# The seam between sequence blocks of a hybrid decoder, reordered on five engines

## The chip, the cores and the metric

The program runs on all 8 cores of one Trainium2 chip, each core on its own data. The metric is the device time of the slowest core in microseconds (us). Engines: PE is TensorE (matrix multiply), DVE is VectorE, ACT is ScalarE, POOL is GpSimd, SP is SyncE, which here only starts DMAs.

## The reference, cut to what matters

The reference is a trunk of 2 layers, each a token-mixing part with two gated parallel branches and then a feed-forward part (FFN). Per core: one prompt of 2048 tokens, and 64 tokens of sampling (16 sequences of 4). The width is 1024.

```python
xn = RMSNorm(x)
q, k, v, u, g = split(xn @ w_in)            # 512 | 128 | 128 | 512 | 2 x 1024
# attention: 8 query heads on 2 key heads, window of 128 keys, QK-norm, ALiBi, a sink logit per head
# S5: h[t] = a * h[t-1] + B u[t] (complex, diagonal, 32 groups x 64 states); y = gelu(Re(C h) + D u)
ssm = y * sigmoid(y @ w_glu + b_glu)
mixed = sigmoid(g_attn) * (attn @ w_attn_o) + sigmoid(g_ssm) * (ssm @ w_ssm_o)
x = x + mixed @ w_out
x = x + relu(RMSNorm(x) @ w_up) ** 2 @ w_down
```

## The kernel before, in words

Activations are transposed: channels on the 128 partitions, tokens along the free dimension. X (float32) holds all 2112 tokens in 8 tiles of 128 channels. The mixing part walks over four blocks b of tokens: b = 0, 1, 2 have 512 tokens, b = 3 has 576 in two pieces of 256 and 320. The FFN follows over all tokens. With two layers l there are 8 blocks, g = 4l + b, and six **seams** from one block to the next (b = 0 to 1, 1 to 2, 2 to 3, in either layer). The first block, l = 0 and b = 0, is called `first`; it has an order of its own.

Each engine has its own written-out program (`pe_program`, `act_program`, `dve_program`, `pool_program`, `sp_program`), and semaphores tie them. The order within an engine is fixed by hand. On PE a block runs so:

- the units k, q0 to q3 (8 matmuls each), each followed by a small sum of squares of the unit before (`stat`), then v
- eight heads h: `values(h)` and `scores(h + 2)`, and with them the tile `out` number h of the block before (w_out, 8 matmuls, into the residual), which reads GA
- eight tiles `ga` (attention gate), each followed by a sum of squares of another block, with the S5 products `ssm_y` (states to outputs) and `ssm_x` (inputs to states) between them
- eight tiles `ao` (w_attn_o, 4 matmuls each), four tiles `u` of the next block, six tiles `gs` (S5 gate)
- four tiles `glu`, then gs6, so0 to so3 (w_ssm_o, 4 matmuls each), `ssm_x(b + 1, 0)`, so4 to so6, gs7, so7

A matmul tile of 512 tokens fills one of PE's eight PSUM banks. `dense` (L839) claims the bank, that is, it waits until the reader of its last content is through. BANK says which bank each tile takes, UNIT_BANKS (L270) the same for the units. Banks 2 and 3 serve scores and `stat`, 6 and 7 the S5 products, 4 to 7 the values.

ACT evaluates: Tanh for the gates, Exp of scores (`exps`), logarithms and exponentials for the denominators and the norms (`root`, `rs`), Gelu of the S5 outputs (`gelu`) and squares for the sums. Sigmoids are done by tanh, so a gated product is (tanh + 1) * tile. DVE forms those products (`mixa` for the attention branch into GA; into the small tiles TX for the S5 branch), the S5 scan in pieces that `step` hands out between other work, the mask on scores (`mask`), norms and residuals. TX lies in the same memory as RSq1 that `root` writes, so `root(0)` of the next block waits for `mix_done`, which counts the additions of TX into GA. POOL does these eight additions a block (`mix`, L2061), and in order with them all weight loads: each is 512 KB into one of 6 ring slots, and waits until the chunk 6 places earlier in LOADS is used up. In layer 0 the first load of a chunk reads float32 weights (wa) and SP writes the bf16 tile back to DRAM (wab, `keep`); later loads read wab.

The S5 branch has its own layout: u of the next block (in R2) goes by 16 small DMAs into UP (`turn_u`, half from SP, half from POOL), and the outputs come back by 16 such DMAs from UP into UY after the fourth `gelu` of the block. `glu` reads UY; DVE then writes the gated product over UY, and so the first of its four writes waits until the last glu tile is done.

## Time and profile before

| what | value |
|---|---|
| median of 3 runs | 1982.08 us (1974.76 to 2001.88) |
| profiled execution, own time | 1980.72 us |
| its span on the slowest core (core 1) | 1979.6 us |
| spans of the 8 cores | 1965.5 to 1979.6 us |
| mean granted TensorE clock of the cores | 0.952 to 0.957 |
| PE, DVE, ACT, POOL busy | 91%, 56%, 36%, 31% of the span |

All the profile's rows come from core 1 of that one execution; times in them are microseconds from the start of the span, durations marked ns are nanoseconds. L1234 is a line of the kernel. As helpers record most instructions, L677 is every dense matmul, L1447 every `tt` and L1450 every `stt` of DVE. An idle time in square brackets is the time in which the engine did nothing just before the row, with what released it.

### The profile page before, as it was taken

The numbers are of one execution on the slowest core, as the hardware profiler recorded it, in microseconds if no ns is written. First come the engines' busy times: TensorE is split into PE (matmuls) and PEld (weight loads), VectorE is DVE, ScalarE is ACT, GpSimd is POOL, SyncE is SP. The second block draws the span as 40 slices with busy tenths as digits, with TensorE's granted clock in tenths as the row PEclk, the third lists the DMA queues.
The fourth block names the chain that finished last, engine by engine and source line by source line (L and its number), as shares of the span: only waits on it lengthen the run. The fifth ranks groups of instructions, "written<-read, shape, count | busy, mean of one in ns | idle before, by whom it ended". The sixth has DMA issues, their size and how long they took to land.

```text
span 1979.6 us, 33170 instructions; the slowest of 8 cores (1965.5 to 1979.6 us)
## 1 busy us (share of the span) xinstructions
PE 1792.9 (91%) x10878; PEld 994.8 (50%) x10878; DVE 1107.4 (56%) x2010; ACT 720.8 (36%) x1226; POOL 609.4 (31%) x825
## 2 busy tenths in 40 slices
PE   4667898989999999999997889898899999999998
PEld 1533444546645555565544444444575555555554
DVE  6563838476474557643456567584748544433434
ACT  6452646454421221213234555454652111111121
POOL 3003233230333443434322151515123333333332
PEclk9589999998888999999998899999999999999999
DMA  9618743453452245654103243444436211222214
GB/s 235 169 33 184 207 134 109 122 126 107 95 115 43 38 78 89 86 86 75 23 22 107 80 134 107 121 124 128 118 105 127 35 31 24 41 44 43 44 22 176
DMA packets 85252, 187.36 MB, mean 95 GB/s; under 512 B 34400, under 2 KB 37600, under 8 KB 85024
## 3 DMA queue, kind: packets, MB, share of 16 engines
q0 software_dynamic: 43056, 143.78, 33.0%
q1 hardware_dynamic: 42032, 41.47, 7.1%
q8 instruction: 94, 1.54, 0.3%
q14 instruction: 70, 0.57, 0.1%
HBM read 214.17 MB, written 36.73 MB: 127 GB/s over the span
## 4 chain that ended last, share of the span: by engine, by line
PE 74%; DVE 8%; ACT 7%; issue 6%; DMA 3%; POOL 2%; SPq 1%; DVEq 0%; ACTq 0%; POOLq 0%
PE PS L677 67%; PE PS L687 2%; ACT a_PT L1223 1%; ACT a_RSq L1256 1%; ACT a_RSq L1255 1%; DMA a_UY<-a_UP 1%; PE PS L713 1%; ACT a_Xc L1088 1%; DVE a_Ma L1447 1%; DMA wr<-wab 1%; POOL a_UY L2044 1%; DVE a_R L1447 1%; DVE a_Mb L1447 1%; POOL a_GA L2066 1%; DVE XN L1450 1%
## 5 line engine op out<-in xcount | busy, mean ns | idle before, releaser
L677 PE MATMUL PS<-XN,wr 128*128 128x512 bf16 (+3 forms) x3536 | 648.6, 339 | 35.9 <-DVE XN L1450 13.4
L1447 DVE TENSOR_TENSOR X<-X,PS 128x512 f32<-128x512 f32 (+1 forms) x640 | 377.9, 594 | 468.4 <-PE PS L677 458.0
L677 PEld LDWEIGHTS PS<-XN,wr 128*128 128x128 bf16 x3536 | 349.8, 100 | 294.1 <-issue 62.2
L677 PE MATMUL PS<-b_H,wr 128*128 128x512 bf16 (+1 forms) x2560 | 477.5, 344 | 5.0 <-DVE X L1447 4.7
L2086 POOL TENSOR_TENSOR b_H<-b_R 128x512 bf16<-128x512 bf16 (+1 forms) x320 | 294.1, 920 | 583.2 <-ACT b_R L1380 559.8
L1380 ACT ACTIVATE b_R<-PS 128x512 bf16<-128x512 f32 (+1 forms) x320 | 167.2, 523 | 741.9 <-PE PS L677 732.4
L677 PEld LDWEIGHTS PS<-b_H,wr 128*128 128x128 bf16 x2560 | 248.3, 98 | 219.8 <-issue 22.5
L677 PE MATMUL PS<-b_XN,wr 128*128 128x512 bf16 x1024 | 229.7, 383 | 0.0
L2006 POOL DMA_DIRECT2D wr<-wab x154 | 82.2, 536 | 474.8 <-PE PS L677 301.6
L677 PEld LDWEIGHTS PS<-b_XN,wr 128*128 128x128 bf16 x1024 | 100.9, 99 | 119.4 <-issue 9.5
L677 PE MATMUL PS<-a_GA,wr 128*128 128x512 bf16 (+2 forms) x640 | 125.9, 349 | 3.8 <-DVE a_GA L1447 2.9
L2066 POOL TENSOR_TENSOR a_GA<-a_GA,a_RSq 128x512 bf16<-128x512 bf16 (+1 forms) x64 | 75.0, 1185 | 68.6 <-DVE a_RSq L1450 67.4
L677 PE MATMUL PS<-a_UY,wr 128*128 128x512 bf16 (+2 forms) x352 | 76.4, 370 | 20.1 <-DMA a_UY<-a_UP 12.4
L1094 ACT ACTIVATE SQ<-X 128x512 bf16<-128x512 f32 (+1 forms) x128 | 79.5, 637 | 37.8 <-DVE X L1450 25.4
L677 PE MATMUL PS<-a_R,wr 128*128 128x256 bf16 (+1 forms) x448 | 80.8, 341 | 7.5 <-DVE a_R L1450 4.9
L1450 DVE SCALAR_TENSOR_TENSOR a_UY<-a_RSq,a_UY 128x512 bf16<-128x512 bf16 x24 | 15.0, 686 | 129.8 <-PE PS L677 129.8
L677 PEld LDWEIGHTS PS<-a_GA,wr 128*128 128x128 bf16 x640 | 60.5, 100 | 53.1 <-issue 9.1
L1670 DVE TENSOR_TENSOR_SCAN a_Xc<-MAGT,a_Ma 128x512 bf16<-128x512 f32 x64 | 82.7, 1307 | 3.8 <-DVE a_Ma L1447 0.8
L1447 DVE TENSOR_TENSOR a_Ma<-a_Xc,PH 128x1024 bf16<-128x1024 bf16 x64 | 44.8, 701 | 62.9 <-ACT a_Xc L1088 62.8
L687 PE MATMUL PS<-SQ,oned 128*128 128x512 bf16 (+2 forms) x160 | 51.6, 375 | 29.2 <-ACT SQ L1094 22.7
L1450 DVE SCALAR_TENSOR_TENSOR XN<-X,par,RS 128x512 bf16<-128x512 f32 (+1 forms) x96 | 77.3, 839 | 0.7 <-DVE X L1447 0.5
L1306 ACT ACTIVATE a_GA<-PS,par 128x512 bf16<-128x512 f32 (+1 forms) x80 | 48.9, 613 | 59.6 <-PE PS L677 59.5
(211 smaller groups left out, 1756.8 us busy)
## 6 DMA issues: line engine op xcount, KB each, us to landing
wr<-wab POOLq DMA_DIRECT2D x154, 512.0 KB, 4.4
wr<-wf POOLq DMA_DIRECT2D x64, 512.0 KB, 7.1
wr<-wa POOLq DMA_DIRECT2D x22, 512.0 KB, 10.4
wab<-wr SPq DMA_DIRECT2D x22, 512.0 KB, 11.7
wab<-wa POOLq DMA_DIRECT2D x22, 512.0 KB, 7.4
yt<-X SPq DMA_DIRECT2D x3, 2048.0 KB, 7.7
X<-xt SPq DMA_DIRECT2D x2, 2048.0 KB, 31.4
X<-xt SPq DMA_DIRECT2D x1, 2304.0 KB, 19.4
```

The costliest lines, as they stand in the source:

```text
L677: mm = pe.matmul(out, lhsT=lh, rhs=rh, start=(i == 0), stop=(i == m))
L687: mm = pe.matmul(PSUM[:, bank, 0:wd], lhsT=oned[:, :], rhs=SQ[piece % 2][:, o:o + wd], start=(piece == 0), stop=(piece == 7))
L713: mm = pe.matmul(PSUM[:, 7, 32 * s:32 * s + 32], lhsT=BXS[l][c][:, s, :], rhs=CD[:, c, 32 * s:32 * s + 32], start=(c == 0), stop=(c == 1))
L1094: act.activation(out=SQ[piece % 2][:, 0:wd], in_=X[:, piece, c0:c0 + wd], func=AF.Square).then_inc(sq_done, 1)
L1306: act.activation(out=GA[:, i, o:o + wd], in_=PSUM[:, BANK[b, "ga", i, si], 0:wd], func=AF.Tanh, scale=0.5, bias=p_col(P_BG, l, 16, i)).the ...
L1380: act.activation(out=B["R%d" % (j % 2)][:, 0:wd], in_=PSUM[:, i % 3, 0:wd], func=AF.Relu).then_inc(relu_done, 1)
L1447: return dve.tensor_tensor(out=out, in0=a, in1=b, op=o)
L1450: return dve.scalar_tensor_tensor(out=out, in0=a, scalar=s, in1=b, op0=o0, op1=o1)
L1670: dve.tensor_tensor_scan(out=Xg[:, c, :], data0=mt, data1=Ma[:, c, :], initial=0.0, op0=ALU.mult, op1=ALU.add).then_inc(g_done, 1)
L2006: pool.dma_start(out=WR[li % RING][:, :], in_=src).then_inc(w_in[li % RING], 16)
L2066: pool.tensor_tensor(out=GA[:, i, o:o + wd], in0=GA[:, i, o:o + wd], in1=T[:, 0:wd], op=ALU.add).then_inc(mix_done, 1)
L2086: pool.tensor_tensor(out=B["H%d" % (x % 2)][:, j, 0:wd], in0=R[:, 0:wd], in1=R[:, 0:wd], op=ALU.mult).then_inc(hf_done, 1)
```

## The change

For blocks b = 0, 1, 2 of both layers, unless said otherwise:

- **Additions.** The eight additions of the S5 branch into GA go from POOL to DVE: product i, then addition i - 1. Of the pieces of the next block's scan two (after product 3 and after product 6) stay between them, two go ahead of the glu products (not in `first`).
- **Gated product.** Not in `first`: it is written to R2 in place of UY, so it doesn't wait for the last glu tile, but for u of the next block to have left R2 (`up_in`). So tiles read R2.
- **S5 outputs earlier.** `ssm_y`, `gelu` and `ssm_x(b, 3)` move ahead by a ga tile or more, and the fourth `ssm_y` from u1 to ao2. DVE finishes the whole fourth scan ahead of `mixa(0)`.
- **State input.** `ssm_x(b + 1, 0)` and ACT's copy of it go ahead of glu (not in `first`).
- **Gates.** Seven gs tiles lie ahead of glu instead of six, gs7 directly behind glu, so0 to so7 after it.
- **Output tiles.** In blocks 1 and 2 out0 goes between the units q1 and q2, out1 ahead of scores(1), and out(h + 2) in head h; ga0 goes ahead of values(7). Residuals follow one head ahead. The PSUM banks of units, so and out are dealt anew.
- **POOL's queue.** The DMAs from UP to UY and from u to UP are started ahead of loads that wait for later tiles: only the loads up to gs2 (in `first` gs3, in b = 3 glu) lie ahead, gs3, glu and so0 between the two, so1 and the next block's behind. SP's write-backs in `first` are gs3 and glu ahead of its own UY DMAs.

```diff
--- before.py
+++ after.py
...
-    return 8 if b == 3 else 6
+    return 8 if b == 3 else 7
...
-    return [("gs", 6)] + [("so", i) for i in range(7)] + [("gs", 7), ("so", 7)]
+    return [("gs", 7)] + [("so", i) for i in range(8)]
...
             if x:
                 yield (b, "st", x - 1, 0)
+            if b in (1, 2) and x == 2:
+                yield (b - 1, "out", 0, 0)
...
-            yield from tiles(b - 1, "out", range(8))
+            yield from tiles(b - 1, "out", range(1 if b < 3 else 0, 8))
...
-                banks[b, "out", i, 0] = i % 2
+                banks[b, "out", i, 0] = i % 2 if b == 2 else (i - 1) % 2 if i else 5
         for d, key in enumerate(order):
-            banks[key] = d % nb
+            banks[key] = (d + 2 * (b in (1, 2))) % nb
...
-UNIT_BANKS = (0, 1, 4, 5)
+def unit_bank(b, x):
+
+    if b in (1, 2):
+        return (0, 1, 4, 0, 1, 4)[x]
+    return ((1, 4, 5, 0) if b == 3 else (0, 1, 4, 5))[x % 4]
...
-    return 6 if b == 3 else 4
+    return (4, 5, 5, 6)[b]
...
-                        keep(("ga0", "ga1", "ga2", "ga3", "ao0", "ao1", "gs0", "gs1", "gs2", "glu"))
+                        keep(("ga0", "ga1", "ga2", "ga3", "ao0", "ao1", "gs0", "gs1", "gs2", "gs3", "glu"))
...
-                        keep(("gs3", "so0", "so1"))
+                        keep(("so0", "so1"))
...
+                Wo = [None] * 4
+
+                def out(h):
+
+                    if h == 0:
+                        w.wait_ge(mix_done, n.up("mix", 8))
+                    if h % 2 == 0:
+                        Wo[h // 2] = weights(8)
+                    dense((b - 1, "out", h, 0), [(cols(Wo[h // 2], h, k, 2), GA[:, k, 0:512]) for k in range(8)], 512, "res", res_done)
...
                     if x == 1 and b > 0:
                         ssm_x(b, 1)
+                    if x == 2 and b in (1, 2):
+                        out(0)
...
+                if b in (1, 2):
+                    out(1)
                 scores(b, 1, qk_base)
                 if b == 3:
                     ssm_x(b, 2)
                 for h in range(8):
+                    if b in (1, 2) and h == 7:
+                        Wg = weights(8)
+                        gate_a(0)
                     values(b, l, h)
                     if h + 2 < 8:
                         scores(b, h + 2, qk_base)
-                    if b > 0:
-                        if h == 0:
-                            w.wait_ge(mix_done, n.up("mix", 8))
-                        if h % 2 == 0:
-                            Wo = weights(8)
-                        dense((b - 1, "out", h, 0), [(cols(Wo, h, k, 2), GA[:, k, 0:512]) for k in range(8)], 512, "res", res_done)
+                    if b in (1, 2) and h + 2 < 8:
+                        out(h + 2)
+                    if b == 3:
+                        out(h)
...
-                        dense((b, "ga", i, si), [(cols(Wg, i, k, 2), XN[:, k, o:o + wd]) for k in range(8)], wd, "ga", ga_out)
+                    if i > 0 or b not in (1, 2):
+                        if i % 2 == 0:
+                            Wg = weights(8)
+                        gate_a(i)
...
-                    if i == (0 if first else 1):
+                    if i == (1 if b == 3 else 0):
                         ssm_y(0)
                     if first and i == 2:
                         ssm_x(b, 2)
-                    if i == (3 if first else 2):
+                    if i == (3 if first else 2 if b == 3 else 1):
                         ssm_y(1)
-                    if i == (5 if first else 4):
+                    if i == (5 if first else 4 if b == 3 else 3):
                         ssm_x(b, 3)
-                    if i == 7 and not first:
+                    if i == (7 if b == 3 else 4) and not first:
...
+                    if i == 2 and b < 3 and not first:
+                        ssm_y(3)
...
-                        if i == 1:
+                        if first and i == 1:
...
-                            rhs = [UY[:, k, 0:512].rearrange("p (d t c) -> p t d c", d=4, t=4) for k in range(4)]
+                            rhs = [(UY if first else R2)[:, k, 0:512].rearrange("p (d t c) -> p t d c", d=4, t=4) for k in range(4)]
...
+                if b < 3 and not first:
+                    ssm_x(b + 1, 0)
...
                         dense((b, "glu", i, si), [(cols(Wl, i, k, 4), UY[:, k, o:o + wd]) for k in range(4)], wd, "glu", glu_sig)
                 if b < 3:
-                    Wg = weights(8)
-                    gate(6)
+                    gate(7)
                 Ws = weights(4)
                 w.wait_ge(st_done, n.up("st", 4 * ns))
                 for i in range(4):
                     branch(i)
-                if b < 3:
+                if first:
                     ssm_x(b + 1, 0)
                 Ws = weights(4)
                 for i in range(4, 8):
-                    if i == 7 and b < 3:
-                        gate(7)
                     branch(i)
                 if b == 3:
...
-                    if i == (1 if first else 2):
+                    if i == (2 if b == 3 else 1):
                         gelu(0)
-                    if i == (5 if first else 3):
+                    if i == (5 if first else 3 if b == 3 else 2):
                         gelu(1)
-                    if i == 5 and not first:
+                    if i == (5 if b == 3 else 3) and not first:
                         states(g, 3)
-                gelu(2)
+                    if i == 5 and b < 3 and not first:
+                        gelu(2)
+                if first or b == 3:
+                    gelu(2)
+                if b < 3 and not first:
+                    gelu(3)
                 if b < 3:
                     for i, _ in enumerate(u_copies(l, b + 1)):
-                        if i == 1:
+                        if first and i == 1:
...
                         act.activation(out=gate_home(b, i)[:, o:o + wd], in_=PSUM[:, BANK[b, "gs", i, si], 0:wd], func=AF.Tanh, scale=0.5,
                                        bias=p_col(P_BG, l, 16, 8 + i)).then_inc(gs_out, 1)
+                if b < 3 and not first:
+                    states(g + 1, 0)
...
-                    if i == 6:
+                    if first:
...
+                if kind == "k":
+                    w.wait_ge(carried, 2 * (4 * l + b + 1))
...
-                    left = [(0, 2), (1, 1), (1, 1), (1, 1), (1, 1)]
+                    left = [(0, 3), (1, 2), (1, 1), (1, 1), (1, 1 if b == 3 else 2)]
...
+                        if b < 3 and x == 3:
+                            residual(b - 1, 0)
...
+                    if b == 3:
                         residual(b - 1, h)
+                    elif b > 0 and h < 7:
+                        residual(b - 1, h + 1)
...
-                step(l, b, 3, 3)
+                step(l, b, 3, 3 if b == 3 or first else 7)
...
+                elif not first:
+                    step(l, b + 1, 0, 2)
+                    w.wait_ge(up_in, n.at("up") + 128)
+                    w.wait_ge(up_in2, n.at("up") + 128)
                 for i in range(4):
                     for si, (o, wd) in enumerate(subs):
                         x = n.up("glu")
                         w.wait_ge(glu_sig, x)
-                        if b < 3:
+                        if b < 3 and not first:
+                            stt(R2[:, i, 0:512], SG4[i], 1.0, UY[:, i, 0:512], ALU.add, ALU.mult).then_inc(st_done, 1)
+                            continue
+                        if first:
                             w.wait_ge(mm_done, num("glu", 3))
                             stt(UY[:, i, 0:512], SG4[i], 1.0, UY[:, i, 0:512], ALU.add, ALU.mult).then_inc(st_done, 1)
...
-                for i in range(8):
+                if b < 3:
+                    gs = n.at("gs")
+                    for i in range(8):
+                        w.wait_ge(gs_out, n.up("gs"))
+                        w.wait_ge(mm_done, num("so", i))
+                        w.wait_ge(mix_done, 8 * g + max(i - 1, 0))
+                        stt(TX[i % 2], gate_home(b, i)[:, 0:512], 1.0, PSUM[:, BANK[b, "so", i, 0], :], ALU.add, ALU.mult).then_inc(mixs_done, 1)
+                        if i > 0:
+                            w.wait_ge(mixs_done, gs + i)
+                            tt(GA[:, i - 1, 0:512], GA[:, i - 1, 0:512], TX[(i - 1) % 2], ALU.add).then_inc(mix_done, 1)
+                        if i in (3, 6):
+                            step(l, b + 1, 0)
+                    w.wait_ge(mixs_done, gs + 8)
+                    tt(GA[:, 7, 0:512], GA[:, 7, 0:512], TX[1], ALU.add).then_inc(mix_done, 1)
+                for i in range(8 if b == 3 else 0):
...
-                    if b < 3 and i >= 3 and i < 7:
-                        step(l, b + 1, 0)
...
-                load_to(l, b, "so1")
+                load_to(l, b, "gs3" if g == 0 else "gs2" if b < 3 else "glu")
...
-                load_to(l, b, "gs3")
+                load_to(l, b, "so0")
                 if b < 3:
                     turn_u(b + 1)
+                load_to(l, b, "so1")
+                if b < 3:
...
-                for i in range(8):
+                if b < 3:
+                    n.up("mix", 8)
+                    load_to(l, b + 1, "q1")
+                for i in range(8 if b == 3 else 0):
                     mix(i)
                     if i == 4:
-                        load_to(*((l, b + 1, "q1") if b < 3 else (l, 3, "out2")))
+                        load_to(l, 3, "out2")
```

## Rows read from the trace of the kernel before

**Rows 1.** The page: busy time, and the chain that ended last.

```profile
PE 1792.9 (91%) x10878; PEld 994.8 (50%) x10878; DVE 1107.4 (56%) x2010; ACT 720.8 (36%) x1226; POOL 609.4 (31%) x825
...
PE 74%; DVE 8%; ACT 7%; issue 6%; DMA 3%; POOL 2%; SPq 1%; DVEq 0%; ACTq 0%; POOLq 0%
```

**Rows 2.** Windows: window, length, busy (xinstructions) of each engine, clock, DMA share, GB/s.

```profile
1202.20:1224.70 22.50, 21.27 (x139) 11.13 (x140) 15.05 (x27) 15.13 (x23) 2.98 (x7) 1.00 0.41 117
1153.46:1182.70 29.24, 23.60 (x156) 11.94 (x157) 23.30 (x34) 16.03 (x26) 14.51 (x15) 1.00 0.34 114
1257.99:1287.51 29.52, 23.60 (x156) 11.84 (x157) 23.30 (x34) 16.29 (x28) 14.50 (x15) 1.00 0.35 117
1363.32:1392.96 29.64, 23.02 (x146) 13.79 (x146) 22.27 (x36) 14.91 (x34) 12.95 (x12) 0.94 0.35 110
188.16:218.38 30.22, 23.54 (x155) 11.93 (x156) 22.38 (x34) 16.23 (x26) 14.09 (x15) 1.00 0.93 237
293.67:322.91 29.24, 23.60 (x156) 11.83 (x157) 23.30 (x34) 16.29 (x28) 14.51 (x15) 1.00 0.33 107
397.81:426.02 28.21, 23.26 (x146) 13.90 (x147) 22.18 (x36) 14.74 (x34) 14.21 (x16) 0.94 0.43 122
```

**Rows 3.** Waits of PE over the span: total us, times, longest us.

```profile
PE PS L777 <- ACT a_PT L1223: 19.1, 23, 1.8
...
PE PS L677 <- DVE a_RSq L1450: 12.7, 10, 1.9
PE PS L677 <- DMA a_UY<-a_UP: 12.4, 5, 7.6
PE PS L777 <- ACT a_RSq L1200: 10.9, 8, 2.6
...
PE PS L677 <- DVE a_UY L1450: 6.8, 6, 1.1
```

**Rows 4.** Groups by form: POOL and DVE in the seam, then DVE at 1200:1260.

```profile
L2066 POOL TENSOR_TENSOR a_GA<-a_GA,a_RSq 128x512 bf16<-128x512 bf16 x8 | 10.9, 1376 | 6.4 <-DVE a_RSq L1450 6.4
...
L1670 DVE TENSOR_TENSOR_SCAN a_Xc<-MAGT,a_Ma 128x512 bf16<-128x512 f32 x2 | 3.4, 1692 | 0.1
...
L1670 DVE TENSOR_TENSOR_SCAN a_Xc<-MAGT,a_Ma 128x512 bf16<-128x512 f32 x4 | 4.8, 1216 | 0.2
...
L1447 DVE TENSOR_TENSOR a_Ma<-a_Ma,a_Mb 128x512 bf16<-128x512 bf16 x4 | 1.5, 421 | 0.2
```

**Rows 5.** Timeline of ACT, second seam of layer 1: start, duration, instruction, idle before.

```profile
1275.13 0.60 ACT L1200 ACTIVATE a_RSq<-PS 128x512 f32<-128x512 f32 x1 [1.08 <-POOL a_GA L2066]
```

**Rows 6.** Timelines of PE, ACT and DVE at the last head, block 1 of layer 1.

```profile
1202.19 0.27 PE L794 MATMUL PS<-a_PT,a_VTO 128*128 128x256 bf16 x1 [0.61 <-DVE a_PT L1447]
...
1204.64 1.89 PE L677 MATMUL PS<-XN,wr 128*128 128x512 bf16 x8
...
1204.95 0.67 ACT L1094 ACTIVATE SQ<-X 128x576 bf16<-128x576 f32 x1
...
1205.15 1.41 DVE L1447 TENSOR_TENSOR a_R<-PS,a_RSq 64x512 bf16<-64x512 f32 x2 [0.47 <-ACT a_RSq L1258]
...
1230.76 3.07 DVE L1450 SCALAR_TENSOR_TENSOR a_GA<-a_GA,PS 128x512 bf16<-128x512 bf16 x5
```

**Rows 7.** PE after an idle stretch, then a window of layer 0, block 3.

```profile
1060.08 3.36 PE L677 MATMUL PS<-XN,wr 128*128 128x512 bf16 x8 [4.23 <-DMA wr<-wab]
...
456.00:460.00 4.00, 2.60 (x68) 2.15 (x68) 1.04 (x3) 0.17 (x1) 0.00 (x0) 0.52 0.37 123
```

**Rows 8.** Timelines of POOL, SP and PE ahead of glu in the first block, and DMA issues.

```profile
167.02 4.37 POOL L2044 DMA_DIRECT2D a_UY<-a_UP  x8
...
164.36 5.78 SPq L618 DMA_DIRECT2D a_UY<-a_UP  x8
...
180.35 4.96 PE L677 MATMUL PS<-a_UY,wr 128*128 128x512 bf16 x16 [7.61 <-DMA a_UY<-a_UP]
...
a_UP<-a_R SPq DMA_DIRECT2D x48, 32.0 KB, 2.0
```

More of the change, by code:

```diff
@@ L885, in block @@
                 scores(b, 0, qk_base)
-                bank = UNIT_BANKS[len(units) % 4]
+                bank = unit_bank(b, len(units))
                 claim(bank)
@@ L895, in block @@
                 if b == 3:
-                    bank = UNIT_BANKS[(len(units) + 1) % 4]
+                    bank = unit_bank(b, len(units) + 1)
                     claim(bank)
```

28 lines of the change are left out of this document (13 added, 15 removed).

## The prediction

> **What bounds the kernel now.** I read the page's busy line and its chain first: PE is busy 91% of the span, and 74% of the chain that ended last is PE's own work; no other engine has more than 8% of it [rows 1]. So time is to be had only where PE stands idle or runs at a lower clock. The change touches only the mixing part, so I cut PE's time there into stretches with the view by windows. In a seam, counted from the start of so0 to scores(2) (for the seam into block 3, to scores(0)), length less busy PE is idle time: 5.6, 5.9 and 6.6 us in layer 1, 6.7, 5.6 and 5.0 in layer 0, together 35.5 us [rows 2]. Second, the list of PE's waits says which come last: 10 waits for products in TX, 12.7 us, which hold the PSUM banks; 5 waits for UY to land, 12.4 us, of which one is 7.6; 6 waits for the gated product, 6.8 us; and scores that wait for ACT, 10.9 us in 8 waits and 19.1 us in 23 [rows 3]. The last sort is mostly inside the heads, which the change leaves alone. If all that the change aims at were gone, it would be some 45 us, 2.3%. Now what it really takes.
>
> **Additions to VectorE, the so tiles and the units.** POOL's 8 additions take 1.38 us on average beside DVE's work [rows 4]. ACT's first logarithm of the next block waits for the last of them until 1275.13, which is 17.1 us after so0 started at 1257.99 [rows 5, 2]. After the change DVE does, for each tile, a product and an addition. Five products in a row take 3.07 us, so each costs 0.60 [rows 6]; an addition of this size takes 0.42 alone, some 0.08 less in a row [rows 4]; I add 0.1 for the semaphore between them: 1.04 us a tile. Two scan pieces of 1.14 each (1.216 less the same 0.08, rows 4) stay between. DVE starts 1.2 us in (a tile of four matmuls and its way out). Product 6 is then through at 1.2 + 6 x 1.04 + 1.14 + 0.7 = 9.3 us, product 7 at 11.5, the last addition at 12.2 instead of 17.1. PE needs 6.9 us for eight so tiles (half of 1.73 each; 1.73 is the eight matmuls of 1.89 less their overlap [rows 6]).
>
> - Seam 0 to 1: k and q0 get their banks; q1 is due at 11.1 and takes the bank of product 7: 0.4 idle. Scores(0) waits for ACT's logarithm as now (mean 10.9 / 8 = 1.4 [rows 3]); out0 and out1 cover the rest. 1.8 idle for 5.6 in layer 1: **3.8 saved**.
> - Seam 1 to 2 deals four banks instead of five: k takes the bank of product 6 (due 6.9, gets it at 9.3) and q0 that of product 7 (0.5). With the 1.4: 4.3 idle for 5.9 and 5.6: **1.6 and 1.3 saved**.
> - Seam 2 to 3: the second piece of k waits for product 6 (1.5), the third q piece for k's norm (0.8, then 0.4), and 1.4: 4.1 for 6.6 and 5.0: **2.5 and 0.9**.
> - The seam of `first` has two waits more. SP there writes glu's weights back before it starts its UY DMAs, and the glu load moves behind POOL's turn: so UY comes later, u leaves R2 later (1.0), and so1, now behind `turn_u` in POOL's queue, is late for so4 (2.0). 4.8 for 6.7: **1.9**.
>
> Sum: 12.0 us. The seam into block 3 shows a clock of 0.94 in 29.6 us [rows 2], so 1.8 us are lost to the clock; with fewer waits I give back half in layer 1, 0.9 (ends 0 and 3.5 with layer 0's). gs7 and the S5 input product leave the seam and are paid ahead of it, at no price but their own time. The additions add 8 x 0.34 = 2.7 us to DVE in each seam; DVE is busy 23.3 of 29.2 us there, and part of that goes: a scan beside POOL's additions takes 1.69 us instead of 1.22 [rows 4].
>
> By the Trainium skill (SBUF — State Buffer, Who interferes with whom) a VectorE instruction with two SBUF inputs and a GpSimd instruction that reads SBUF exclude each other for the whole instruction, whichever starts first. The scan row agrees in kind, with 0.48 us added; if each scan had to sit out a whole addition, as that rule allows, 1.38 us would be added to each, and the relief of the two scans in a seam would be 2.8 us of DVE time instead of 1.0. The sum above doesn't use it.
>
> **Ahead of glu.** The fourth `gelu` moves up by five ao and two u tiles, some 5 x 0.87 + 2 x 1.73 = 7.8 us. All of UY's DMAs then start in the ao tiles. The new danger is UP: PE stands at `ssm_x(b + 1, 0)` ahead of glu and needs all 16 DMAs of u. After the last u tile: 0.7 for the copy, 5.8 for eight starts (the SP row of UY), 2.0 to land [rows 8], 8.5 us, hidden by seven gs tiles, 12.1 us. If that cover were gone it would cost 8.5 a seam. So the four waits of later blocks, 12.4 - 7.6 = 4.8 us [rows 3], go. In `first` the order of SP's queue works against it: now glu's write-back ends and UY's DMAs start at 164.36, POOL's at 167.02, and glu starts at 180.35 [rows 8]. POOL can start at about 160 after the change, but loads glu only then; it lands about 175, SP's eight starts take 5.8, landing 2 to 3: glu at 183.5, of which gs6 (1.73), now ahead, is work: 1.4 lost. Net **3.4 saved**.
>
> **From glu to so0.** The product no longer waits for the last glu tile, but DVE has two scan pieces (2.0 us) first and then 4 x 0.60: it ends some 0.8 us after gs7, against 6.8 / 6 = 1.1 now [rows 3]. Five seams: **1.5 saved**.
>
> **What is late next: the last head.** In blocks 1 and 2 out6 and out7 used to stand around values(7) and ga0 behind; now ga0 alone stands ahead of it and nothing behind. The next thing on PE is the sum of squares of piece 0, which ACT does only after the last denominator, and then ssm_y(0), whose bank 6 is held by the last head until DVE's `attn(3)`. In the trace values(7) starts at 1202.19, the square is done at 1204.95 + 0.67, 3.4 us later, and attn(3) at 1206.56, 4.4 us later; today 3.5 us of out7 and ga0 fill that [rows 6]. PE has 0.65 of values and 0.4 of sums to do: idle 3.3, and 0.4 further on, against 1.2 in that stretch today [rows 2]. And ga0 takes a bank of scores(7) and waits 1.0 for `exps(7)` instead of 0.6 for the mask. 2.5 + 0.4 = 2.9 us in each of four blocks: **11.6 lost**. Such a gap can also cost clock: after 4.23 us of idle PE eight matmuls took 3.36 instead of 1.89, 1.5 us lost [rows 7, 6], the pace of 1.2 instead of 2.4 GHz. After shorter waits the heads show 1.00. Ends 0 and 6.0 us; between them I take half, **3.0 lost**.
>
> **Sum.** 12.0 + 0.9 + 3.4 + 1.5 - 11.6 - 3.0 = 3.2 us. The profiled execution took 1980.7 us (span 1979.6), 1.4 below the median of the runs. 1980.7 - 3.2 = 1977.5; I say **1977**. FFN, heads and block 0's gates: nothing, their order stays.
>
> **Rivals.**
>
> 1. The last head's gap isn't there, since PE comes to it later than I think or ACT and DVE sooner. For: in the heads DVE gets its residuals one head earlier. Against: the order on PE is plain. All 14.6 us stay: 1963. Chance 0.25.
> 2. Slower: the gap takes the clock with it for longer. Place: ga1 of blocks 1 and 2. It decides when a gap loses over (3.0 + 3.2) / 4 = 1.55 us of clock. For: in layer 0 a window of 4 us after idle PE shows 0.52, so 1.9 us lost, and it was not over there [rows 7]; twice that is 3.8 a gap, 15.2 in four for 3.0: 1989. Against: the 4.23 us wait lost only 1.5. Chance 0.2.
> 3. DVE becomes the bound of the seam, as the additions (+2.7 us) and the residual delay the norms: half of the 12.0 goes, 1983. Against: contention goes too. Chance 0.1.
>
> My forecast has 0.45. Range 1958 to 1990: both outer rivals, with their bounds (clock given back up to 3.5, half a microsecond a seam). Two per cent, about what a measurement of this kernel can tell from no change, are 1942 and 2021: none of the cases reaches them. Faster 0.05, within 0.92, slower 0.03.
>
> **What would show it.** In the windows: idle in the seams falls from 35.5 to some 24 us, least in seam 1 to 2; the wait for UY is left once, longer than 7.6 - 1.7; the first logarithm of the next block comes 12 to 13 us after so0. At the last head of blocks 1 and 2 a new wait for ACT's SQ of about 2.7 us and one for `attn(3)`, perhaps with a clock under 1.00 behind. I am wrong if PE waits for UP ahead of glu, if the last head has no gap, or if the time falls under 1958.

## The result, and the profile after

The changed kernel takes 1983.7 us in the median, beside 1983.1 for the kernel before on the same chip. Both medians take in executions in which a die ran in a slower state; of the others alone the ratio is 1.0065, 95% interval 1.0037 to 1.0093: some 13 us **slower**, though under 2%. Measured a second time it was 1.0096 (1.0081 to 1.0111). I had forecast 3 us less. The profiled execution took 1981.0 us (span 1979.9), as long as that of before; but in that of before the clock in layer 0's mixing part was lower on every core (0.873 in the mean of the eight, 0.913 after), which hides the loss. So I compare layer 1, from the first scores of block 0 to the first down projection of the FFN: 454.5 us before, 461.1 after on the profiled cores, **6.6 lost**. Over all eight cores of these executions it is 450.7 to 456.7 us before and 457.6 to 461.5 after, with medians of 453.1 and 461.1: one core by itself is good to some 3 us.

The busy line and the chain of the page, after:

```profile
PE 1779.5 (90%) x10878; PEld 989.8 (50%) x10878; DVE 1109.5 (56%) x2058; ACT 722.1 (36%) x1226; POOL 547.9 (28%) x777
...
PE 76%; DVE 9%; ACT 6%; issue 5%; DMA 2%; POOL 1%; DVEq 0%; SPq 0%; ACTq 0%; POOLq 0%
```

Against [rows 1], POOL has lost 61 us and DVE has gained 2; nothing here shows the loss. The windows do. After, layer 1: the seams into blocks 1, 2 and 3, then for block 1 scores(2) to values(7), and values(7) to ao0, and for block 2 scores(2) to values(7); columns as in rows 2:

```profile
1147.46:1175.58 28.12, 24.60 (x155) 12.37 (x156) 22.97 (x42) 14.68 (x24) 3.23 (x7) 1.00 0.35 113
1254.91:1286.79 31.88, 26.29 (x156) 12.73 (x157) 22.97 (x43) 14.72 (x26) 3.76 (x8) 0.95 0.32 99
1367.90:1391.95 24.05, 19.22 (x129) 11.89 (x130) 20.22 (x42) 13.23 (x32) 1.66 (x4) 1.00 0.30 92
...
1175.58:1198.87 23.29, 17.68 (x116) 8.75 (x117) 16.54 (x27) 12.46 (x16) 2.12 (x4) 1.00 0.37 104
1198.87:1221.55 22.68, 19.41 (x123) 10.17 (x122) 17.72 (x33) 15.15 (x23) 2.23 (x5) 0.92 0.26 80
1286.79:1311.31 24.52, 19.30 (x116) 9.35 (x117) 16.87 (x27) 12.46 (x16) 1.59 (x3) 0.93 0.32 94
```

Work has crossed the bounds of these stretches: the seams into blocks 1 and 2 lose gs7 and a state input product (2.18 us) and gain two output tiles (3.46); that into block 3 only loses 2.18; the last head loses 3.46. With that allowed for, the seams in [rows 2] go 2.4 faster, 1.1 slower and 3.4 faster; from ao0 to so0 2.1 us are gained in blocks 1 and 2 and 1.0 in block 0; the last head loses 3.65 and 3.6. And the heads, which I had put at nothing, take 23.29 instead of 19.49 us in block 1, with the same work on PE; this is their window before:

```profile
1182.70:1202.19 19.49, 17.52 (x116) 8.72 (x117) 18.13 (x31) 12.46 (x16) 1.58 (x3) 1.00 0.35 124
```

That is 3.8 us lost in block 1. In block 2 it is 5.2, of which 1.7 are clock (PE is busy for 19.3 us instead of 17.6, at 0.93). What stands in the heads is in the list of waits. PE after, total us, times, longest:

```profile
PE PS L683 <- DVE X L1482: 18.8, 16, 1.7
...
PE PS L683 <- DMA a_UY<-a_UP: 7.2, 1, 7.2
```

No such row is in [rows 3]: L1482 writing X is the **residual**, which frees the bank of an output tile. The timeline of PE and DVE in the heads of block 1 (start, duration, instruction, idle before and what ended it):

```profile
1183.61 1.89 PE L683 MATMUL PS<-a_GA,wr 128*128 128x512 bf16 x8 [1.65 <-DVE X L1482]
1191.24 1.89 PE L683 MATMUL PS<-a_GA,wr 128*128 128x512 bf16 x8 [1.65 <-DVE X L1482]
...
1180.60 0.68 DVE L1479 TENSOR_TENSOR a_R<-PS,a_RSq 64x512 bf16<-64x512 f32 x1 [1.28 <-ACT a_RSq L1283]
1182.77 0.69 DVE L1482 SCALAR_TENSOR_TENSOR X<-PS,X 128x512 f32<-128x512 f32 x1
```

The tile on PE at 1183.61 belongs to the head two ahead. There are two banks for the tiles, so it needs the residual of the tile two before it, and DVE does that at 1182.77, behind `attn` (which waits 1.28 us for ACT's denominators) and a mask. The values of the next head stand behind the tile on PE, the next denominators wait for those, and the next `attn` for these: the wait is in a loop, once for each pair of heads.

At the last head, PE after:

```profile
1202.55 0.41 PE L693 MATMUL PS<-SQ,oned 128*128 128x256 bf16 x2 [3.07 <-DVE a_R L1479]
1203.86 3.30 PE L683 MATMUL PS<-XN,wr 128*128 128x512 bf16 x8
...
1314.94 0.38 PE L693 MATMUL PS<-SQ,oned 128*128 128x512 bf16 x1 [3.02 <-ACT SQ L1119]
1315.85 3.52 PE L683 MATMUL PS<-XN,wr 128*128 128x512 bf16 x8
```

That is the gap that I expected, with its clock: eight matmuls take 3.30 and 3.52 us instead of 1.89, near the pace of 1.2 GHz.

### The profile page after: what moved, and what is told of

The parts are those of the page before. It is cut to its first block, busy times and chain, and to the rows that moved or that the text cites. A ratio compares the mean times of both kernels' runs of the same rounds, so it can differ in the third digit from the quotient of the medians.

```text
span 1979.9 us, 33159 instructions; the slowest of 8 cores (1970.0 to 1979.9 us)
## 1 busy us (share of the span) xinstructions
PE 1779.5 (90%) x10878; PEld 989.8 (50%) x10878; DVE 1109.5 (56%) x2058; ACT 722.1 (36%) x1226; POOL 547.9 (28%) x777
## 4 chain that ended last, share of the span: by engine, by line
PE 76%; DVE 9%; ACT 6%; issue 5%; DMA 2%; POOL 1%; DVEq 0%; SPq 0%; ACTq 0%; POOLq 0%
PE PS L683 69%; PE PS L693 2%; DMA wr<-wab 1%; DVE a_R L1482 1%; ACT a_RSq L1281 1%; PE PS L719 1%; ACT a_RSq L1280 1%; DVE a_Ma L1479 1%; DVE X L1479 1%; ACT a_PT L1248 1%; DVE a_R L1479 1%; DVE a_PT L1479 1%; ACT a_Xc L1113 1%; DVE XN L1482 1%; ACT a_RSq L1283 1%
## 5 line engine op out<-in xcount | busy, mean ns | idle before, releaser
L683 PE MATMUL PS<-XN,wr 128*128 128x512 bf16 (+3 forms) x3536 | 641.7, 337 | 34.8 <-DVE XN L1482 14.0
L683 PE MATMUL PS<-b_H,wr 128*128 128x512 bf16 (+1 forms) x2560 | 472.6, 342 | 6.4 <-DVE X L1479 5.8
L683 PEld LDWEIGHTS PS<-b_H,wr 128*128 128x128 bf16 x2560 | 246.7, 98 | 218.0 <-issue 10.7
L683 PE MATMUL PS<-a_R,wr 128*128 128x512 bf16 (+2 forms) x608 | 114.9, 347 | 12.7 <-DVE a_R L1482 10.4
L683 PEld LDWEIGHTS PS<-a_R,wr 128*128 128x128 bf16 x608 | 59.8, 100 | 62.5 <-issue 16.6
L1704 DVE TENSOR_TENSOR_SCAN a_Xc<-MAGT,a_Ma 128x512 bf16<-128x512 f32 x64 | 76.5, 1218 | 3.6 <-DVE a_Ma L1479 0.6
L1482 DVE SCALAR_TENSOR_TENSOR XN<-X,par,RS 128x512 bf16<-128x512 f32 (+1 forms) x96 | 78.2, 848 | 0.5 <-DVE TS L1479 0.2
L1479 DVE TENSOR_TENSOR a_R<-PS,a_RSq 64x512 bf16<-64x512 f32 x64 | 44.1, 689 | 57.0 <-ACT a_RSq L1283 55.8
L1248 ACT ACTIVATE a_PT<-PS 128x1024 bf16<-128x1024 f32 x64 | 65.0, 1016 | 19.7 <-PE PS L783 19.6
```

The costliest lines, as they stand in the source:

```text
L683: mm = pe.matmul(out, lhsT=lh, rhs=rh, start=(i == 0), stop=(i == m))
L1248: act.activation(out=PT[:, h % 2, 0:1024], in_=PSUM[:, 2:4, :].rearrange("p a c -> p (a c)"), func=AF.Exp).then_inc(exp_done, 1)
L1479: return dve.tensor_tensor(out=out, in0=a, in1=b, op=o)
L1482: return dve.scalar_tensor_tensor(out=out, in0=a, scalar=s, in1=b, op0=o0, op1=o1)
L1704: dve.tensor_tensor_scan(out=Xg[:, c, :], data0=mt, data1=Ma[:, c, :], initial=0.0, op0=ALU.mult, op1=ALU.add).then_inc(g_done, 1)
```

## The experiments

Runs 1 to 4, 5 to 7 with the changed kernel again, and 8 to 11 were each made together; between these groups ratios are compared only through the kernel before. "Stage" is layer 1 as above, on the slowest core of each profiled execution, which the rows come from; behind it stands the median of its eight cores.

| kernel | ratio to before, 95% interval | stage, us | median of cores |
|---|---|---|---|
| before | 1 | 454.5 | 453.1 |
| changed | 1.0065 [1.0037, 1.0093] | 461.1 | 461.1 |
| changed, again | 1.0096 [1.0081, 1.0111] | 461.5 | 461.2 |
| 1 residual ahead of attn | 1.0015 [1.0004, 1.0026] | 454.3 | 452.4 |
| 2 ga1 behind values(7) | 1.0060 [1.0048, 1.0073] | 458.5 | 458.2 |
| 3 output tiles back | 0.9958 [0.9943, 0.9974] | 447.3 | 447.6 |
| 4 write-back late | 1.0094 [1.0072, 1.0117] | 461.1 | 460.9 |
| 5 additions alone, on before | 0.9927 [0.9912, 0.9942] | 447.1 | 444.6 |
| 6 = 1, with out7 and ga0 behind the heads | 1.0025 [1.0015, 1.0035] | 454.2 | 454.2 |
| 7 = 3, with other banks | 0.9923 [0.9908, 0.9938] | 443.5 | 443.3 |
| 8 = 7, write-back late | 0.9867 [0.9821, 0.9912] | 444.0 | 442.5 |
| 9 = 7, additions on GpSimd | 1.0024 [0.9997, 1.0052] | 457.3 | 456.2 |
| 10 = 7, out0 ahead of scores(0) | 0.9975 [0.9946, 1.0004] | 448.0 | 447.9 |
| 11 = 7, output tiles behind the heads | 1.0184 [1.0136, 1.0232] | 471.8 | 471.3 |

**1. Residuals ahead of attn.**

```
-                    elif b > 0 and h < 7:
+                    elif b > 0 and h % 2 == 0:
                         residual(b - 1, h + 1)
...
                     filler(2 * i)
+                    if b in (1, 2) and i < 3:
+                        residual(b - 1, 2 * i + 2)
                     attn(i)
```

> The changed kernel with one edit: in blocks 1 and 2 VectorE does the residual of output tile 2i + 2 ahead of attn(i), not behind it and the mask. Theory A (two output tiles ahead with only two PSUM banks: the tile of an even head waits for a residual that stands behind attn, which waits for ScalarE's denominators): the two waits of 1.65 us in each of the four blocks go, 13 us less than the changed kernel, so a ratio of about 1.000 to the kernel before (changed kernel 1.0065). Rival B (VectorE has simply too much to do in the heads): the same work in another order, the ratio stays at 1.005 to 1.007.

Measured 1.0015, 6.8 us off the stage. The same two tiles of block 1:

```profile
1178.42 0.59 PE L683 MATMUL PS<-a_GA,wr 128*128 128x512 bf16 x2 [0.31 <-DVE X L1482]
1184.35 0.59 PE L683 MATMUL PS<-a_GA,wr 128*128 128x512 bf16 x2 [0.31 <-DVE X L1482]
```

They wait 0.31 instead of 1.65 us, and scores(2) to values(7) takes 19.9 instead of 23.3, where the kernel before took 19.5. So the wait for the residual is **shown** as the cause of all but 0.4 us of the heads' loss in this block: one line's place on an engine that isn't the bound.

**2. ga1 behind the last head.**

```
+                    if i == 0 and b in (1, 2):
+                        gate_a(1)
-                    if i > 0 or b not in (1, 2):
+                    if i > 1 or b not in (1, 2):
```

> The changed kernel with one edit: in blocks 1 and 2 the gate tile ga1 stands directly behind values(7), ahead of the sum of squares 0 and ssm_y(0). Theory (nothing covers the last head's denominators and attn(3)): of the 3.05 us gap ahead of that sum 1.7 us are filled and the slow eight matmuls behind it (3.3 to 3.5 us instead of 1.89) come back, 3 us in each of four blocks, 12 us less than the changed kernel, a ratio of about 1.0005. Rival (ScalarE is the bound of the gate tiles, since it has squares, gates, gelus and a table load there): the gap moves to the next sums, the ratio stays above 1.004.

```profile
1198.39 0.41 PE L696 MATMUL PS<-SQ,oned 128*128 128x256 bf16 x2 [1.35 <-DVE a_R L1484]
1200.85 0.64 PE L696 MATMUL PS<-SQ,oned 128*128 128x256 bf16 x2 [1.38 <-ACT SQ L1124]
```

A tile of 1.73 us was put in, and 2.73 of the 3.07 us are still waited for, now in two pieces. The stage gained 2.6 us, so the gap and its clock are worth something; but the theory expected 1.0005, and the ratio, 1.0060, is one that the rival expected (above 1.004). The place is short of work for longer than one tile.

**3. The third part undone.** The output tiles go back into their own heads, ga0 behind them, the residuals as before; additions, gs7, state input and glu stay as changed, and so do the banks of the units and of so. The edit, cut to its main place:

```
...
-                    if b in (1, 2) and h + 2 < 8:
-                        out(h + 2)
-                    if b == 3:
+                    if b > 0:
                         out(h)
...
```

> The changed kernel with its third part undone: the output tiles stand in the heads as in the kernel before (tile h in head h), ga0 behind values(7), residuals as before; additions on VectorE, earlier S5 outputs and the new queue of GpSimd stay. Theory (the loss is all in this part: heads 3.8 to 5.2 us and last head 3.6 us a block, some 32 us in four blocks, against a fill of the seams worth 1 to 2 us each): 26 us less than the changed kernel, a ratio of 0.992 to 0.995. Rival (the additions on VectorE and the input product ahead of glu are the loss): the ratio stays at 1.00 or above.

Measured 0.9958, just above the expected 0.992 to 0.995 and far from the rival's: the third part costs 13.8 us in the stage of layer 1, and turns the rest, which gains, into a loss.

**4. The write-back behind the UY transfers.**

```
-                        keep(("ga0", ..., "gs0", "gs1", "gs2", "gs3", "glu"))
+                        keep(("ga0", ..., "gs0", "gs1", "gs2"))
...
-                        keep(("so0", "so1"))
+                        keep(("gs3", "glu", "so0", "so1"))
```

> The changed kernel with one edit: in the first block SP writes the weight tiles gs3 and glu back only after its DMAs to UY and UP. Theory (SP's queue stands behind the landing of glu's weights, so UY comes late): the wait of 7.2 us for UY in the first block falls under 1 us and the slow matmuls behind it go, 7 to 9 us less than the changed kernel, a ratio of 1.002 to 1.003. Rival (UY waits for the last gelu or for the DMA queues, full of weights): 0 to 2 us, a ratio of 1.005 to 1.0065.

A miss for the theory: 1.0094, no gain.

```profile
187.98 0.27 PE L734 MATMUL PS<-a_UP,BM 128*128 128x128 bf16 x1 [4.39 <-DMA a_UP<-a_R]
205.54 3.57 PE L683 MATMUL PS<-a_GA,wr 128*128 128x512 bf16 x8 [5.00 <-DMA wr<-wa]
```

The 7.2 us for UY are gone, and come back ahead of UP and of out0's weights, 9.4 in all. Transfers in this block are late as a whole; a tile asked for earlier meets its weights later.

**5. The additions alone, on the kernel before.** The loop over `mix` on VectorE as in the change, with four scan pieces between its products as before, GpSimd's without it, and k's norm waits for `carried`. The load of q1, which stood between GpSimd's additions, no longer waits for them.

> The kernel before, with the first part of the change alone: VectorE makes the eight additions of blocks 0 to 2, GpSimd has none, nothing else is moved. Theory: the last addition, which releases the next block's first logarithm, comes at 1.2 + 8 x 1.04 + 4 scan pieces of 1.14 = 14.1 us after so0 instead of 17.1, and tiles of so get their banks back sooner; so 1.5 to 2.5 us are saved in each of six seams, 9 to 15 us, ratio 0.9925 to 0.9955. Rival: VectorE, 23 of 29 us busy there already, becomes the bound with 2.7 us more, nothing is saved, ratio 0.999 or over; then the gain of the version with the output tiles put back (0.9958) is from the order of gs7, the state input and glu.

0.9927, at the good end: 14 us for the first part alone. Of PE's waits, only 1.8 us went with the load of q1 (in the first block PE waited 1.81 us for it before, and doesn't here). The stage takes 447.1, as in run 3, where the reordering of gs7, state input and glu stands too; by the median of the cores it is even 3 us shorter than there, and the ratio is lower. So as it stood that reordering, with its banks, was worth nothing or less; run 7 says why.

**The changed kernel again.**

> The changed kernel once more, unedited, beside the others, so that their ratios have a common base. Both theories: ratio to the kernel before 1.005 to 1.008 (1.0065 was measured first). If it stood under 1.003 here, the run with the residuals moved (1.0015) would have shown little, and the run with ga1 behind the last head (1.006) would have been a loss and not a small gain.

1.0096, a little over what was expected, and its stage, 461.5, is that of the first. So run 1 gives back 5 to 8 thousandths, and run 2's gain, 0.5 to 3.6, stays uncertain in the ratio; in the stage it is 2.6 to 3.0 us.

**6. Cover given back at the last head.** On run 1:

```
-                    if b in (1, 2) and h == 7:
-                        Wg = weights(8)
-                        gate_a(0)
...
-                    if b in (1, 2) and h + 2 < 8:
+                    if b in (1, 2) and h + 2 < 7:
                         out(h + 2)
-                    if b == 3:
+                    if b == 3 or b > 0 and h == 7:
                         out(h)
```

> The changed kernel with the residuals moved ahead of attn (as in the first experiment, 1.0015), and in blocks 1 and 2 out7 given back to its place behind values(7), and ga0 behind it; out0 to out6 stay two heads ahead. Theory: the wait of 3.07 us behind values(7) is a lack of work there, so two tiles behind it fill it; of the 3.0 to 3.6 us in four blocks 9 to 12 us come back, 1.0015 falls to 0.9955 to 0.997. Head 5 has no tile then, and may lose 0.5 to 1 us to scores(7) and values(6). Rival, which the run with ga1 put behind values(7) spoke for: the wait only moves on to the next use of the banks or to head 5, ratio 0.9995 or over.

The rival holds: 1.0025, and in layer 1 a stage of 454.2 beside run 1's 454.3. Block 1:

```profile
1186.49 0.37 PE L800 MATMUL PS<-a_PT,a_VTO 128*128 128x256 bf16 x1 [4.04 <-DVE a_PT L1475]
...
1182.01 0.68 ACT L1276 ACTIVATE a_RSq<-PS,par 64x512 f32<-64x512 f32 x1 [1.53 <-PE PS L802]
...
1184.21 0.68 DVE L1475 TENSOR_TENSOR a_R<-PS,a_RSq 64x512 bf16<-64x512 f32 x1 [0.87 <-ACT a_RSq L1279]
1185.65 0.69 DVE L1475 TENSOR_TENSOR a_PT<-a_PT,EB 128x1024 bf16<-128x1024 bf16 x1
```

The gap behind values(7) is gone, and one of 4.04 us stands ahead of it, where head 5 now has no tile. The rows show what it is made of: values(5) ends at 1181.6, ACT's denominators start at 1182.01, `attn` at 1184.21, the mask at 1185.65, values(7) at 1186.49: 4.9 us, in which PE does only what has been left to it.

**7. Other banks.** On run 3; k and q0 of block 2 get banks that no tile of so holds, in block 3 the second piece of k gets bank 5:

```
-        return (0, 1, 4, 0, 1, 4)[x]
-    return ((1, 4, 5, 0) if b == 3 else (0, 1, 4, 5))[x % 4]
+        return ((0, 1, 5, 4, 0, 1) if b == 1 else (4, 5, 0, 1, 4, 0))[x]
+    return ((1, 5, 4, 0) if b == 3 else (0, 1, 4, 5))[x % 4]
```

> The version with the output tiles put back in their own heads (0.9958), and the units of blocks 1 to 3 dealt to banks that no tile of so holds last: k of block 2 takes bank 4 and q0 bank 5, k's second piece in block 3 takes bank 5. Theory: the waits of 2.62 us (block 2) and 1.75 us (block 3) were for a bank and go; the next norm, which needs the last addition and ACT's logarithm, gives 0.5 to 1 us of each back: 1 to 3 us a layer, ratio 0.993 to 0.995. Rival: the last addition releases the first logarithm anyway, so the wait moves as a whole to the third or fourth q unit or to scores(0): ratio 0.9955 to 0.9965.

0.9923, a little better than expected, and 3.8 us off the stage. In run 3, as in the changed kernel, k of block 2 waited for the bank of product 6; here ACT's first logarithm waits for the last addition, 12.4 us after so0 (1229.94). Run 3's PE, then run 7's ACT:

```profile
1246.66 0.59 PE L681 MATMUL PS<-XN,wr 128*128 128x512 bf16 x1 [2.62 <-DVE a_RSq L1470]
```

```profile
1242.29 0.60 ACT L1213 ACTIVATE a_RSq<-PS 128x512 f32<-128x512 f32 x1 [1.14 <-DVE a_GA L1467]
```

The change dealt block 2's banks so that k needs that of so6, and lost there what the earlier gs7 and glu brought. With the better banks the version is level with run 5, the additions alone on the kernel before (0.9923 and 0.9927; 443.3 and 444.6 us by the median of the cores): the reordering costs nothing now, but no gain of it is shown either.

**8. Run 7, with the write-back late** (the edit of run 4).

> The version with the better banks (out tiles in their own heads, 0.9923), and in the first block SP writes gs3 and glu's weights back behind its UY transfers, as in the kernel before. Theory: PE stands 7.2 us ahead of glu there for UY; with the write-back out of the way that wait falls to under 1.5. In the changed kernel it came back as waits for UP (4.39) and for the weights of out0 (5.00); here out0 isn't asked for early, so only UP's 4.4 comes back: 1.5 to 3 us saved, ratio 0.9905 to 0.9925. Rival: the transfers of the first block are all late together, and the wait only moves to whatever is asked for next: ratio 0.9925 to 0.994.

0.9867, the best of all (1938.7 us beside 1962.4) and better than the expected 0.9905, which lies in its wide interval. The expectation's "as in the kernel before" holds for gs3 alone: glu's write-back stood ahead of the UY transfers there too. PE in the first block:

```profile
181.68 3.61 PE L681 MATMUL PS<-a_UY,wr 128*128 128x512 bf16 x16 [1.13 <-DVE a_UY L1470]
199.35 1.01 PE L681 MATMUL PS<-XN,wr 128*128 128x512 bf16 x2 [4.10 <-DMA wr<-wab]
```

No wait for UY is left (5.5 us in run 7), and 4.1 of it is now one for weights. Layer 0's stage (first scores to first down projection) is 498.8 us instead of 501.9 on the profiled cores, and 494.8 instead of 501.7 in the median of the eight: most of the 8 us between the medians of the runs. From the FFN of layer 0 to the first scores of layer 1 the profiled core of run 7 takes 2.7 us more, but the medians of the cores are equal there (489.3 and 489.4), so that is the core and not the edit.

**9. Run 7, with the additions on GpSimd** (the edit of run 5 turned round).

> The same version (0.9923) with the first part undone: GpSimd makes the eight additions of blocks 0 to 2 again. Theory: the additions on VectorE were worth 0.0073 of the time by themselves; taken out of this version they cost about as much, ratio 0.9985 to 1.0015, and the first logarithm of the next block waits for the last addition until 16 us or more after so0. Rival: what the other parts bring (gs7 and the state input ahead of the seam, new banks) overlaps with it, and they keep half of the gain alone: ratio 0.995 to 0.997.

1.0024: the additions are worth 0.010 here, 20 us, more than the 14 alone. In this order of the queue the load of q1 counts for more: PE's waits for weights are 12.9 us in four, and 5.2 in one in run 7. ACT, then PE, in the seam into block 2:

```profile
1263.70 0.60 ACT L1213 ACTIVATE a_RSq<-PS 128x512 f32<-128x512 f32 x1 [4.52 <-POOL a_GA L2097]
```

```profile
1262.29 1.89 PE L681 MATMUL PS<-XN,wr 128*128 128x512 bf16 x8 [1.19 <-DMA wr<-wab]
1266.67 0.38 PE L681 MATMUL PS<-SQ,blk 128*128 128x512 bf16 x1 [2.49 <-ACT SQ L1203]
```

The logarithm comes 15.7 us after so0 and not 12.4, and the squares queue behind it on ACT. The load of q1, which stands between GpSimd's additions in its queue again, is late as well, so this run undoes two things together.

**10. out0 alone ahead of scores(0).**

```
+                if b in (1, 2):
+                    out(0)
                 scores(b, 0, qk_base)
```

> The same version (0.9923) with out0 of blocks 1 and 2 alone taken ahead of scores(0), into the bank that is free there, its residual behind the norm of q2; head 0 then has no output tile, the others keep theirs. Theory (the heads go at the pace of a chain through ACT and VectorE, and the tiles in them are its cover, so a tile taken out of a head costs its own time where it goes, less what it covers there): it covers the wait of 1.11 us for the logarithm ahead of scores(0), and costs 0.6 of 1.73; the first head keeps its length: 0 to 1 us lost in each of four blocks, ratio 0.9923 to 0.9945. Rival (my prediction's premise: a tile is worth its full length wherever it fills a wait): 1.1 us saved in each, ratio 0.9895 to 0.991.

```profile
1155.78 0.59 PE L683 MATMUL PS<-a_GA,wr 128*128 128x512 bf16 x2 [2.38 <-DVE a_R L1474]
1165.79 0.37 PE L800 MATMUL PS<-a_PT,a_VTO 128*128 128x256 bf16 x1 [2.43 <-DVE a_PT L1471]
```

Worse than both sides said, and not a clean test: in block 1 the bank that I gave the tile was q1's, whose norm it waited for (2.38), and head 0 without its tile waits 2.43: 3.5 us lost from so0 to values(7). The loss is on every core (49.1 to 49.4 us, for 44.7 to 45.8 in run 7). In block 2, where the bank was free, the same stretch took 1.1 less on the profiled core, the way the rival says; but run 7's cores differ by more than that (45.3 to 48.2 us, for 47.0 to 47.2 here), so a gain there is not shown. What the run shows is that a tile ahead costs when its bank is not free by then.

**11. All output tiles behind the heads,** residuals too.

> The same version (0.9923) with all eight output tiles of blocks 1 and 2, and their residuals, moved out of the heads and behind the last head. Theory (the heads are paced by the chain values, ACT's denominators, attn, mask, values of the next pair): a pair of heads takes 5.9 us with its two tiles (3.5 us) and still 4.9 to 5.6 without them, so the heads shorten by 2 to 4 us in all while 13.8 us of tiles stand behind: 10 to 12 us lost in each of four blocks, ratio 1.012 to 1.018. Rival (PE's own work sets the pace of the heads, 17.7 us busy of 20.2): a pair falls to 2.5 to 3.5 us, and the ratio stays under 0.999.

1.0184, a little above the expected range, 51 us more than run 7, 12.8 in each block. Windows of block 1: scores(2) to values(7), then to ao0.

```profile
1179.49:1199.45 19.96, 9.16 (x61) 4.53 (x61) 14.15 (x24) 12.37 (x16) 0.00 (x0) 0.52 0.16 65
1199.45:1235.47 36.02, 35.69 (x194) 17.21 (x195) 22.83 (x39) 15.15 (x23) 4.59 (x9) 0.93 0.35 103
```

The heads take 20 us with half the work on PE, and 19.24 in block 2 (clock 0.52 there too). Pairs of heads follow each other at 5.6 us without tiles and at 5.9 with them. Of the 3.5 us of tiles in a pair all but 0.3 were cover. The kernel before had this row too; its block 0 of layer 1 has no output tiles (scores(2) to values(7) again):

```profile
1079.09:1098.92 19.83, 9.22 (x62) 4.51 (x62) 14.87 (x26) 12.27 (x16) 0.00 (x0) 0.54 0.17 59
```

I had cut the seams into windows and not the heads. Both windows without tiles are at the clock level of 1.2 GHz, so with less on PE the chain's matmuls are slower as well; how much of the 5.6 us that is, no run tells.

## Why the prediction was wrong, by its own steps

- **"FFN, heads and block 0's gates: nothing, their order stays": failed.** FFN is the same (445.1 and 445.7 us in layer 1). In the heads of blocks 1 and 2 of layer 1 9.0 us were lost, and 10.7 in layer 0 by the same windows (24.4 and 24.7 us instead of 19.2). The order of the heads does not stay: each has the tile of two heads on, and the two banks for tiles stay two. I had asked of each tile what it covers, and not when its bank comes free. Run 1 gives most of it back with the residuals' place alone.
- **No gain of the third part.** I had priced it as work that covers seam waits, paid for at the last head. Windows of before with and without tiles, 19.5 and 19.8 us, say that a tile in a head is almost free, so taking two out can only cost. With the residual's place put right 6.9 of the 13.8 us stay lost (stages of runs 6 and 3, 454.2 and 447.3); from so0 to ao0 of block 1 run 6 takes 71.5 us and run 3 67.8 with the same work.
- **The last head: right in kind, right in size by luck, misread in meaning.** 2.9 and 0.75 a block for gap and clock; 3.65 and 3.6 measured in all. But of the 3.65 in block 1 2.0 are idle time (3.27 of 22.68 us, for 1.23 of 22.50) and 1.6 are PE busy for longer, for 2.5 (0.4 of the 2.9 were for ga0, in the heads) and 0.75: the gap was put too high, the clock too low, and the sum fits all the same. And it isn't a gap that a tile closes: runs 2 and 6 moved it.
- **Additions: mis-sized.** The last addition was to end 12.2 us after so0 and ends at 12.3 (1254.91 to 1267.2); seams were to gain 12.0 us in six. Alone they gain 14 in all (run 5), with good banks 20 (run 9). The first logarithm in the seam into block 2 comes 15.6 us after so0 in the changed kernel (1254.91 to 1270.49), not 12 to 13: k waits for its bank, and its square and sum stand ahead of the logarithm. I had k's bank at 9.3 (9.7 in run 3) and charged 2.4 us for it, without following k's own way on. Behind that wait k and q0 also ran slowly, 5.3 us for both instead of 3.6.

```profile
1268.17 0.60 ACT L1215 ACTIVATE SQ<-PS 128x512 bf16<-128x512 f32 x1 [10.78 <-PE PS L683]
1270.49 0.59 ACT L1225 ACTIVATE a_RSq<-PS 128x512 f32<-128x512 f32 x1
```

- **Seam by seam,** layer 1: 3.8 forecast and 2.4 measured, 1.6 and minus 1.1 (with a clock of 0.95), 3.4 and 3.4. The last is luck too: 2.5 of idle time and 0.9 of clock were forecast, 1.8 and 1.6 measured. Idle PE in the six seams falls from 35.5 to 29.8 us, not to 24. In the first block q1's load is late by 1.72, which the kernel before had too (1.81); the wait of 2.0 for so1's weights that I had there does not come. The sum of squares ahead of out1 waits 1.13 for residual(0), whose bank it shares, which I had not seen.
- **Contention: a mean misread, and the relief too small.** I took 0.48 us from each of two scans, from a mean of 1.69 [rows 4]. In the seam into block 2 of layer 1 the two behind it are unlike: the scan that started beside an addition took 2.18 us, the other 1.21, which is what all scans take after the change (1.22). DVE, then POOL, before:

```profile
1268.56 2.18 DVE L1670 TENSOR_TENSOR_SCAN a_Xc<-MAGT,a_Ma 128x512 bf16<-128x512 f32 x1
1271.24 1.21 DVE L1670 TENSOR_TENSOR_SCAN a_Xc<-MAGT,a_Ma 128x512 bf16<-128x512 f32 x1
...
1268.51 1.14 POOL L2066 TENSOR_TENSOR a_GA<-a_GA,a_RSq 128x512 bf16<-128x512 bf16 x1 [0.52 <-DVE a_RSq L1450]
```

The scan started 0.05 us into the addition, which had 1.09 to go, and took 0.97 longer than alone. So for the scan that overlapped the trace agrees, within what GpSimd's rough spans allow, with the rule of the Trainium skill (SBUF — State Buffer, Who interferes with whom) by which two such instructions exclude each other for a whole instruction. The 2.8 us a seam that I had worked out by it do not come, as only one of the two overlapped. And scans are not all: the products of the S5 branch, with both inputs in SBUF, were longer as well. Before and after (busy us, mean ns), then the scans of runs 7 and 9, which differ in where the additions are:

```profile
L1447 DVE TENSOR_TENSOR a_Mb<-a_Xc,PH 128x1024 bf16<-128x1024 bf16 x64 | 53.4, 834 | 0.0
L1479 DVE TENSOR_TENSOR a_Mb<-a_Xc,PH 128x1024 bf16<-128x1024 bf16 x64 | 43.9, 686 | 0.0
...
L1692 DVE TENSOR_TENSOR_SCAN a_Xc<-MAGT,a_Ma 128x512 bf16<-128x512 f32 x64 | 76.5, 1218 | 3.6 <-DVE a_Ma L1467 0.6
L1692 DVE TENSOR_TENSOR_SCAN a_Xc<-MAGT,a_Ma 128x512 bf16<-128x512 f32 x64 | 91.4, 1450 | 3.4 <-DVE a_Ma L1467 0.3
```

The scans, both products (into Ma and Mb) and their sum take 210.8 us before and 188.7 after; 188.7 in run 7 and 210.4 in run 9. That is 22 us, 3.7 a seam, where I had 1.0, and more than the 20 us of the 48 additions. So the additions cost VectorE nothing in all: it is busy for 1107.4 us before and 1109.5 after.

- **Ahead of glu: right.** UY is waited for once, 7.2 us; UP ahead of glu never in later blocks; ao0 to so0 gains 2.1 in blocks 1 and 2 and 1.0 in block 0 for 1.2 + 0.3 forecast. The first block was to lose 1.4: glu starts at 181.34 instead of 180.35 [rows 8], with 1.73 us of gs6 ahead, 0.7 gained, though the glu tiles then take 5.96 instead of 4.96 us. "From glu to so0" was put too high: PE's wait for the gated product falls from 1.13 to 0.99 us a seam, 0.14 and not 0.3. The three rows of PE for these two points:

```profile
181.34 5.96 PE L683 MATMUL PS<-a_UY,wr 128*128 128x512 bf16 x16 [7.20 <-DMA a_UY<-a_UP]
207.95 1.89 PE L683 MATMUL PS<-XN,wr 128*128 128x512 bf16 x8 [1.72 <-DMA wr<-wab]
...
1171.43 0.38 PE L683 MATMUL PS<-SQ,blk 128*128 128x512 bf16 x1 [1.13 <-DVE X L1482]
```

- **Rivals.** The gap of the last head is there, so rival 1 is out. Rival 2 was to decide when a gap lost over 1.55 us of clock; the last heads show 1.6 and 1.7 us more of PE busy, about that bound. Rival 3 gave 1983 us, and 1983.7 was measured: that is luck. VectorE did not become the bound of the seams, where the additions alone gain 14 us (run 5); what its late residuals held up were the banks in the heads.

In sum for layer 1: seams 4.7 gained, ao0 to so0 5.3, last heads 7.2 lost, heads 9.0 lost; with 0.3 gained ahead of ao0 in block 0 and 0.7 lost in block 3 that makes the 6.6 lost in the stage. Without the loss in the heads it would have been a gain. Run 8 keeps the parts that do not lose, with banks and a write-back that the change did not have.

## What to carry to other kernels

Before a tile is moved out of a stretch, compare two windows of that stretch, one with such tiles and one without: if they are equally long, a chain on other engines sets the pace, and the tiles in it cost nothing where they are. When a tile is issued earlier, follow its bank: which instruction frees it, what stands ahead of that instruction on its own engine, and whether that in turn waits for something behind the tile. And look at who holds the bank of the first unit of the next block: here that choice alone decided whether the reordering cost anything beside the additions alone (0.9958 and 0.9923, for 0.9927).

## What the hardware showed that I had not expected

The granted clock was 0.52 to 0.54 in the heads without tiles (before, block 0; run 11), at the level of 1.2 GHz, and 1.00 in the same heads with them in the kernel before, at 2.4 GHz. It isn't always 1.00 with tiles: run 7 shows 0.92 and 0.94, run 10 0.85 and 0.84 in those heads, and no run here separates what set it.

Additions of 0.42 us on VectorE in place of 1.14 to 1.38 on GpSimd are worth 14 to 20 us of 1962, with the load that stood between them. VectorE was the busier engine there (23.3 of 29 us before, 23.0 of 28 to 32 after), and yet it had room: in a seam its eight additions take 3.3 us, and its scans and products, which no longer overlap with GpSimd's additions, take 3.7 less.
